# Token-half tails, split norm steps, no barriers and a w_out product ordered by mixer in a fused 4-layer forward pass

**Profiler page.** The page is one execution under the profiler, slowest core; times in us unless marked ns, Lnnn a source line. Parts: engine busy times, 40 slices in busy tenths (PEclk is TensorE's granted clock), DMA queues, the critical chain, the costliest instruction groups (busy, mean ns, idle before and its releaser), DMA issues. The chain is left out here.

```text
span 1793.3 us, 27055 instructions
## 1 busy us (share of the span) xinstructions
PE 1627.3 (91%) x11064; PEld 1494.6 (83%) x11064; DVE 1123.7 (63%) x1827; ACT 905.2 (50%) x1446; POOL 423.4 (24%) x273
## 2 busy tenths in 40 slices
PE   6999999999999888899979888799997979879998
PEld 6989999878998776899858677699986769769986
DVE  3667555546788566578955665477645656557763
ACT  5654445335444454544445565456644656446652
POOL 1242344232443100154310341002210143001220
PEclk8999999999999889999989889899998988889999
DMA  6332112136889331688942200645551310435550
GB/s 256 117 113 95 48 71 106 59 116 228 327 334 352 123 145 61 241 323 336 349 153 75 91 1 1 257 149 184 185 178 46 119 46 1 183 101 187 188 188 24
DMA packets 39691, 276.09 MB, mean 154 GB/s; under 512 B 4496, under 2 KB 4624, under 8 KB 8080
## 3 DMA queue, kind: packets, MB, share of 16 engines
q1 hardware_dynamic: 39568, 274.37, 41.7%
HBM read 273.31 MB, written 1.05 MB: 153 GB/s over the span
## 5 line engine op out<-in xcount | busy, mean ns | idle before, releaser
L506 ACT ACTIVATE wh<-ring 128x1024 fp32r<-128x1024 f32 (+4 forms) x428 | 439.0, 1028 | 551.4 <-PE ps L528 544.8
L514 DVE TENSOR_TENSOR wl<-ring,wh 128x1024 fp32r<-128x1024 f32 (+4 forms) x366 | 454.8, 1247 | 378.8 <-ACT wh L506 374.1
L526 PE MATMUL ps<-hTh,wh 128*128 128x256 f32 x1904 | 550.5, 289 | 9.5 <-DVE hTl L633 9.5
L527 PE MATMUL ps<-hTl,wh 128*128 128x256 f32 x1904 | 542.1, 285 | 0.0
L528 PE MATMUL ps<-hTh,wl 128*128 128x256 f32 x1904 | 541.6, 284 | 0.0
L526 PEld LDWEIGHTS ps<-hTh,wh 128*128 128x128 f32 x1904 | 366.4, 192 | 16.1 <-issue 10.8
L527 PEld LDWEIGHTS ps<-hTl,wh 128*128 128x128 f32 x1904 | 366.7, 193 | 0.0
L528 PEld LDWEIGHTS ps<-hTh,wl 128*128 128x128 f32 x1904 | 366.3, 192 | 0.0
L522 POOL TENSOR_TENSOR wl<-ring,wh 128x1024 fp32r<-128x1024 f32 x62 | 163.5, 2637 | 422.2 <-ACT wh L506 422.2
L532 PE MATMUL ps<-cst,arena 128*128 128x128 f32 x568 | 96.8, 310 | 69.1 <-ACT arena L590 52.4
L1328 DVE SCALAR_TENSOR_TENSOR arena<-arena 128x1024 f32<-128x1024 f32 x96 | 155.4, 1630 | 3.1 <-DMA arena<-in_ws 3.1
(11 more groups left out here) (438 smaller groups left out, 2415.6 us busy)
## 6 DMA issues: line engine op xcount, KB each, us to landing
ring<-in_ws SPq DMA_DIRECT2D x197, 1024.0 KB, 4.9
arena<-in_ws SPq DMA_DIRECT2D x48, 1024.0 KB, 8.3
ring<-in_ws SPq DMA_DIRECT2D x5, 768.0 KB, 4.3
ring<-in_ws SPq DMA_DIRECT2D x4, 512.0 KB, 3.5
cst<-in_cst SPq DMA_DIRECT2D x1, 1731.0 KB, 9.0
ring<-in_ws SPq DMA_DIRECT2D x2, 780.0 KB, 4.0
rowt<-in_rowp SPq DMA_DIRECT2D x2, 610.0 KB, 10.0
x_sb<-in_x SPq DMA_DIRECT2D x1, 1024.0 KB, 4.9
```

The costliest lines, as they stand in the source:

```text
L506: ac.act(unit_hl(u)[0], unit_src(u), ACT.Copy).then_inc(*W.a(("hi", u)))
L514: ve.tt(l, unit_src(u), h, OP.subtract).then_inc(*W.v(("lo", u)))
L526: pe.mm(o_, lh, rh, start=start, stop=False)
L527: pe.mm(o_, lh, rl, start=False, stop=False)
```

**Timings so far.**

| | before |
|---|---|
| median of 3 runs | 1794.7 us (1794.41 to 1795.9) |
| profiled execution, its own time | 1795.04 us |
| its span | 1793.3 us |
| mean granted clock of TensorE | 0.944 |
| TensorE (PE) busy | 1627.3 us, 91% |
| VectorE (DVE) busy | 1123.7 us, 63% |
| ScalarE (ACT) busy | 905.2 us, 50% |
| GpSimd (POOL) busy | 423.4 us, 24% |
| DMA | 276.09 MB, mean 154 GB/s |

**Computes.**

```python
def _rms_norm(x, g):  # x * rsqrt(mean(x*x) + eps) * g
...
# first block, in short
x = x + gdn(_rms_norm(x, norm_mix[0]))
x = x + ffn(_rms_norm(x, norm_ffn[0]))
x = x + mla(_rms_norm(x, norm_mix[1]))
x = x + ffn(_rms_norm(x, norm_ffn[1]))
x = _rms_norm(x, final_norm)
# second block, as in the reference
for l in range(DEPTH):
    mod = cond @ ada_w[l] + ada_b[l]
    sh1, sc1, g1, sh2, sc2, g2 = [m[:, None, :] for m in jnp.split(mod, 6, axis=-1)]
    h = _rms_norm(x, norm1_g[l]) * (1.0 + sc1) + sh1
    pa, pb, pc, pd = _split(h @ w_in[l], GROUP_COLS)
    ya = _rwkv7_mixer(pa, ...)
    yb = _diff_attn_mixer(pb, ...)
    yc = _spatial_gating_mixer(pc, ...)
    yd = _forgetting_attn_mixer(pd, ...)
    y = jnp.concatenate([ya, yb, yc, yd], axis=-1)
    x = x + g1 * (y @ w_out[l])
    h = _rms_norm(x, norm2_g[l]) * (1.0 + sc2) + sh2
    x = x + g2 * _conv_glu_ffn(h, ffn_up[l], ffn_conv[l], ffn_conv_b[l], ffn_down[l])
```

**Change tried.** The last three k tiles of every product of 1024 columns are taken together, piece by piece (`tail_N`), so that the first 128 tokens' sums end before the others; `close` orders the residual, squares and norm of the first half beside the second half's pieces. The norm works per token half, each half shared by VectorE (640 columns) and ScalarE (384), with an early `Sqrt` of one column. With a shift, ScalarE writes the full value, VectorE copies the high part, and VectorE and GpSimd take the low parts in turn. The final norm and the next norm are taken from the same x: its scale is worked out from both sums of squares, and x itself is written later by GpSimd. The barriers are dropped; a few marks stay for the transfers that need them. The transposes of the mixers' outputs and the products of w_out go in the order of the mixers (spatial gating, differential attention, forgetting attention, RWKV), amid the last five steps of RWKV. The first gate's row comes after them, the second's amid the FFN. The load of x and the store of the output are split, and some units' low parts change engine.

```diff
+WOK = (4, 5, 2, 3, 6, 7, 0, 1)
-        groups += [(f"wo{l}", pieces_N(f"wo{l}", 8), [1, 2, 3, 4, 5, 0]), ...
+        groups += [(f"wo{l}", pieces_N(f"wo{l}", 8, order=WOK), [1, 0, 2, 3]), ...
...
+        TAIL = 3
+        PIECES = ((0, 0), (0, 1), (1, 0), (1, 1))
...
+        def tail_N(pe, name, kt, banks, lh, ll, come, St):
+            for t, n in PIECES:
+                yield "tail", t, n
+                c, d = slice(128 * t, 128 * t + 128), cols_of(t, n)
+                for k in range(kt - TAIL, kt):
+                    u = UIX[name, k]
+                    if (t, n) == (0, 0):
+                        pe.wait_ge(*lo_done(u))
+                        for w_ in come(k):
+                            pe.wait_ge(*w_)
+                    hi, lo = unit_hl(u)
+                    m = mm3(pe, piece(banks, t, n), lh(k)[:, c], ll(k)[:, c], hi[:, 0, d], lo[:, 0, d], False, k == kt - 1)
+                    if (t, n) == (1, 1) and k < kt - 1:
+                        m.then_inc(*W.t(("used", u)))
+                m.then_inc(*St.t(("sum", t, n)))
...
         def norm_a(ac, n, at, gain, bias):
...
-            ac.act(xn[:, 0:1024], x3[:, 0, :], ACT.Copy, scale=STAT[:, 0:1]).then_inc(*N.a((n, "x0")))
+                c = slice(1024 * t + 640, 1024 * t + 1024)
+                ac.act(xn[:, c], zf[:, c] if n == 4 else x3[:, t, 640:1024], ACT.Copy, scale=STAT[:, t:t + 1]).then_inc(*N.a((n, "x", t)))
...
+                    ac.act(xn[:, 256 * (k % 4):256 * (k % 4) + 256], nbank(n, k), ACT.Identity, scale=gain[:, k:k + 1],
+                           bias=bias[:, k:k + 1]).then_inc(*N.a((n, "f", k)))
...
         def norm_v(ve, n, at, gain, bias):
...
-                        ve.ts(d, src, g, bias[:, kt:kt + 1], OP.mult, OP.add).then_inc(*N.v((n, "f", kt)))
-                        ve.wait_ge(*N.v[n, "f", kt])
-                        ve.tt(hTl[:, kt, :], d, hTh[:, kt, :], OP.subtract).then_inc(*N.v((n, "l", kt)))
+                    ve.cp(hTh[:, k, :], f).then_inc(*N.v((n, "h", k)))
+                    if k % 2 == 0:
+                        ve.wait_ge(*N.v[n, "h", k])
+                        ve.tt(hTl[:, k, :], f, hTh[:, k, :], OP.subtract).then_inc(*N.v((n, "l", k)))
+        def norm_p(po, n, at):
+            for k in range(1, 8, 2):
+                yield "k", k
+                po.wait_ge(*N.v[n, "h", k])
+                po.tt(hTl[:, k, :], arena[:, at + 256 * (k % 4):at + 256 * (k % 4) + 256], hTh[:, k, :], OP.subtract).then_inc(*N.p((n, "l", k)))
...
+        def final_p(po):
+            for t in range(2):
+                yield "x", t
+                po.wait_ge(*FN.v["rstd"])
...
+                po.tt(x3[:, t, :], z3[:, t, :], bc(ZSTAT[:, t:t + 1], [128, 1024]), OP.mult).then_inc(*FN.p(("x", t)))
...
-        BARRIERS = ["go", "f0", "mla", "f1", "fin", "mix0", "wo0", "g0", "mix1", "wo1"]
+        MARKS = ["go", "mla", "fin", "mix0"]
...
+        def close(tid, res, n, first):
+            nt, U = f"n{n}", UIX[first, 0]
+            z = (lambda t, m: of("fin", [("z", t, m)])) if n == 4 else (lambda t, m: [])
+            fm = lambda t: of("fin", [("mean", t)]) if n == 4 else []
+            r = lambda t, m: of(res, [(t, m)]) + z(t, m)
+            g = lambda t, m: of(tid, [("tail", t, m)])
+            return (of(nt, ["pre"]) + g(0, 0) + r(0, 0) + g(0, 1) + r(0, 1) + fm(0) + of(nt, [("mean", 0)] * (n != 4) + [("sqrt", 0), ("scale", 0)]) + g(1, 0) +
+                    [[("fill", U + 1)]] + r(1, 0) + g(1, 1) + of(nt, [("T", 0)]) + r(1, 1) + fm(1) +
+                    of(nt, [("mean", 1)] * (n != 4) + [("sqrt", 1), ("scale", 1), ("T", 1)]) + of(nt, [("k", k) for k in range(8)]) + [[("fill", U + 2)]])
...
-            plan_ += [[("bar", f"mix{l}")]]
...
-            plan_ += of(f"gr{l}0", range(2)) + weave((0, of(f"yt{l}", range(4))), (1.5, of(f"wo{l}", range(8)))) + of(f"rw_{l}", SUMS)
-            plan_ += [[("bar", f"wo{l}")]] + of(f"gr{l}1", range(2)) + norm_steps(5 + 2 * l)
+            wos, yts = of(f"wo{l}", range(8 - TAIL)), of(f"yt{l}", (2, 1, 3, 0))
+            plan_ += [yts[0], rest[0], yts[1], rest[1], wos[0], yts[2], rest[2], wos[1], rest[3], wos[2], rest[4], wos[3], yts[3], wos[4]]
+            plan_ += of(f"gr{l}0", range(2)) + close(f"wo{l}", f"rw_{l}", 5 + 2 * l, f"f{l + 2}u")
...
+                           (20.5, of(f"gr{l}1", range(2))), (2 * NF + 2.7, of(f"dn{s}", range(NF - TAIL))))
...
+        for t, n in PIECES:
+            plan_ += of("dn3", [("tail", t, n)]) + of("rf3", [(t, n)])
```

More of the change, by code:

```diff
@@ L272, in pieces_tok, with pieces_N @@
             yield ((key, blk), a_ // kp, kp * n, lambda ap, c0=a_ % kp, c=b_ - a_: ap[:, c0 * n:(c0 + c) * n].rearrange("p (k n) -> p k n", k=c), 0)
-    def pieces_N(key, kt, pool=0):
-        for k in range(kt):
+    def pieces_N(key, kt, pool=0, order=None):
+        for k in order or range(kt):
             yield ((key, k // 2), 0, SLOTW, lambda ap, k=k: ap[:, 1024 * (k % 2):1024 * (k % 2) + 1024].unsqueeze(1), pool)
@@ L311, in weight_units @@
             turn = loads[-1].slot + 1
+    for name in ("f0u", "mi0", "f1u", "win0", "f2u", "win1", "f3u"):
+        units[index[name, 1]].pool, units[index[name, 2]].pool = True, False
+    for name, n in (("go", 16), ("f0d", NF), ("f1d", NF)):
+        for i in range(n - 3, n):
+            units[index[name, i]].pool = False
     return loads, units, index
@@ L414, in build_program, with marks @@
         OWN = {"t": [s.t for s in STAGES], "a": [s.a for s in STAGES], "v": [s.v for s in STAGES], "p": [s.p for s in STAGES]}
[L416 to L420, removed]
+        def marks(kind):
+            for key in MARKS:
+                yield key
+                for s in OWN[kind]:
+                    s.at[key] = s.n
         def all_at(e, key):
@@ L425, in all_at @@
                     e.wait_ge(*s[key])
[L427 to L430, removed]
         plan = stream_plan()
@@ L493, in ring_s @@
                             sp.wait_ge(*s["end"])
+                    if gate == f"ry{l}":
+                        sp.wait_ge(*RW[l].t["y", 1])
                     if gate == f"sg{l}":
@@ L554, in unit_tok @@
             m.then_inc(*W.t(("used", u)))
[L556 to L569, removed]
-                m.then_inc(*W.t(("used", u)))
@@ L573, in sq_done, with unit_N @@
[L573 to L577, removed]
+        def unit_N(pe, name, kt, banks, lh, ll, come):
+            for k in range(kt - TAIL):
+                yield k
+                u = UIX[name, k]
+                pe.wait_ge(*lo_done(u))
+                for c in come(k):
+                    pe.wait_ge(*c)
+                hi, lo = unit_hl(u)
+                for t in range(2):
+                    c = slice(128 * t, 128 * t + 128)
+                    for n in range(2):
+                        d = slice(512 * n, 512 * n + 512)
+                        m = mm3(pe, psum[banks[2 * t + n]], lh(k)[:, c], ll(k)[:, c], hi[:, 0, d], lo[:, 0, d], k == 0, False)
+                m.then_inc(*W.t(("used", u)))
@@ new lines, in build_program, with nbank, sq_done @@
+        STAT, MEAN = small[:, 0:2], small[:, 12:14]
+        ZSQ, ZMEAN, ZSTAT = small[:, 640:644], small[:, 646:648], small[:, 648:650]
+        NBANKS = {n: (4, 5, 6, 7) if n == 1 else (0, 1, 4, 5) if n in (3, 5, 7) else (0, 1, 2, 3) for n in range(8)}
+        def nbank(n, k):
+            return psum[NBANKS[n][k % 4]][:, 256 * (k // 4):256 * (k // 4) + 256]
+        def sq_done(n, t, m):
+            return {0: N.a, 1: OP_.a, 2: F[0].a, 3: ML.a, 4: F[1].a, 5: L2[0].a, 6: F[2].a, 7: L2[1].a}[n]["sq", t, m]
@@ L590, in norm_a @@
-            ac.act(xn[:, 0:1024], x3[:, 0, :], ACT.Copy, scale=STAT[:, 0:1]).then_inc(*N.a((n, "x0")))
-            for k2 in range(4):
-                yield k2
-                ac.wait_ge(*N.t[n, k2])
-                ac.wait_ge(*DMA["col"]["col"])
[L595 to L601, removed]
+            if n:
+                yield "pre"
+                ac.wait_ge(*DMA["cst"]["cst"])
+                ac.act(small[:, 10:11], C["ones"][:, 0:1], ACT.Sqrt).then_inc(*N.a((n, "pre")))
@@ new lines, in norm_a @@
+            for t in range(2):
+                if n == 0:
+                    yield "sq", t
+                    ac.wait_ge(*DMA[f"x{t}"][t])
+                    for m in range(2):
+                        ac.act(xn[:, 1024 * t:1024 * t + 1024][:, cols_of(t, m)], x3[:, t, cols_of(t, m)], ACT.Square,
+                               accum_out=small[:, 4 + 2 * t + m:5 + 2 * t + m]).then_inc(*N.a(("sq", t, m)))
+                yield "sqrt", t
+                ac.wait_ge(*(FN.v["mean", t] if n == 4 else N.v[n, "mean", t]))
+                ac.wait_ge(*sq_done(n, t, 1))
+                src = (ZSQ if n == 4 else small[:, 4:8])[:, 1 + 2 * t:2 + 2 * t]
+                ac.act(STAT[:, t:t + 1], src, ACT.Sqrt, scale=1.0 / D, bias=MEAN[:, t:t + 1]).then_inc(*N.a((n, "sqrt", t)))
+                yield "scale", t
+                ac.wait_ge(*N.v[n, "rstd", t])
```

(125 more changed lines are left out.)

180 lines of the change are left out of this document (96 added, 84 removed).

**Outcome.** Change in run time: -2.9%.

| | before | after |
|---|---|---|
| median, four runs each | 1795.3 us (1794.41 to 1797.29) | 1744.7 us (1738.59 to 1749.0) |
| profiled execution: own time, span | 1795.04, 1793.3 us | 1741.18, 1739.4 us |
| mean granted clock of TensorE | 0.944 | 0.960 |
| TensorE busy | 1627.3 us | 1622.0 us |

The ratio of after to before is 0.9714 (95% interval 0.9678 to 0.975): 50.6 us less between the medians, 53.9 us less between the profiled spans. TensorE does the same 11,064 matrix instructions; what fell is the time in which it stands still.

The account below looks back on a forecast made before the run. The prediction took TensorE, busy for 91% of the span, to set the time. Terms for less standing still (16, 16, 6, 10, 6, 4 and 4 us) summed to 62 us, giving 1733 us, between 1705 and 1765.

Parts of the forecast that it names:

- The step that named the mechanism: Joins other than w_out's: first 128 tokens scaled beside the last quarter's products, two engines sharing the rest; 2 us for each of five.
- w_out's joins: After w_out, 12.1 us of waits go and the gate's 16 products (3.77 us each time) leave the join; 16 us together.
- The final norm: First block's final norm with its own pass over x: its wait should fall from 11.6 to about 5 us; 6 us.
- The other joins: First 128 tokens scaled beside the last quarter's products, 1,024 columns left for two engines; 2 us for each of five, 10 us.
- low halves with a shift: Products behind a norm wait 9.5 us for low halves; those with a shift lose one of two VectorE passes; 6 us.
- The end: After the last product, read as stopping at 1783.35 us: with quarters, three of four sums are done earlier; 4 us.
- The mixers' end: w_out products of finished mixers fill TensorE's idle time there, busy for 4.06 of 10 us; 8 us a layer, 16 us.
- Fewer stretches at half the clock: On TensorE, less standing still should also leave fewer half-clock stretches; 4 us.
- The strongest way against: w_out's early splits and transposes delay RWKV in both layers, held units starve every join's first products; 1805 us, slower 0.05.

**Why the prediction was right, and where its steps missed.**

The forecast was 1733 us, between 1705 and 1765, from a sum of 62 us. Measured were 1744.7 us and 50.6 us less than before; between the profiled executions, whose parts can be laid beside the terms, 53.9 us less.

A "join" here is the time from the end of a product of 1024 columns to the first product that uses the next norm. Joins 1 to 4 follow the gated delta net, FFN 0, MLA and FFN 1 (with the final norm), 5 and 7 the two w_out products, 6 and 8 FFN 2 and 3; join 8 ends with the kernel. A "stage" is the time between two joins.

**The main cause.** The kernel is faster because TensorE stands still for less time in the joins, where it awaits residual, squares and norm: they fell from 94.6 to 46.5 us in sum, 48.1 of the 53.9 us. Of what was undone alone, the last three k tiles taken piece by piece weigh most: with one tile instead of three the kernel took 1774.87 us, 30.2 us more than the change, and the joins 73.9 us. A piece's products then last 0.7 us. VectorE has 0.69 us of work for it in joins 1 to 3 and 1.4 us in joins 5 to 7, where a gate comes in, ScalarE has its square (0.73 us), and both have the first half's norm steps in between. So this work spills over the last product: the last add ends 2.45 us behind it in join 2 and 8.8 us in joins 5 and 7, instead of 0.7 and 3.3 us with three tiles, where a piece lasts 2.1 us. The tail does not explain all: in join 2, which fell by 5.1 us, 0.8 us is the earlier end of the squares, 1.9 us a table load for the square root (1.28 us) done ahead and a sum no longer needed, 0.7 us the shared scaling and 1.7 us that eight transposes at the full clock are left of sixteen at half. The table load and the shared scaling were not undone by themselves.

**The step that named the mechanism held by half.** The prediction said that the joins gain 2 us each since the first 128 tokens are scaled beside the last quarter's products and the rest is shared. With both halves' norm steps put behind the last residual the joins grew by 6.9 us, about 1 us each, but the kernel took 1745.21 us, the same: 4.9 us came back outside the joins, 1.7 of them in the first stage. So the early scaling, square root and transposes of the first half bought nothing that the time shows.

**The terms of the sum.**
- w_out's joins, 16 us for the lost waits and the moved row of the gate: the two gaps fell from 16.23 and 15.77 to 7.47 us, 17.1 us. The two rows named add up to 19.6 us (12.1 and twice 3.77), so 16 was an estimate below them. The waits did not go as a whole: TensorE now waits 4.4 us in each for the scaling. The gate's row did stand in the chain. Before, in join 7, the mean was ready at 1584.42 us, but the square root stood in ScalarE's order behind the gate's copies, which waited for the gate's products, and started at 1588.61 us:

```profile
1584.25 0.17 DVE L613 TENSOR_SCALAR small<-small 128x2 f32<-128x2 f32 x1
```

```profile
1588.12 0.60 ACT L2730 ACTIVATE arena<-ps 128x512 f32<-128x512 f32 x1 [1.03 <-PE ps L2723]
1588.61 0.20 ACT L588 ACTIVATE small<-small 128x2 f32<-128x2 f32 x1
```

- The final norm, 6 us: its gap fell from 15.83 to 7.22 us, 8.6 us.
- The other joins, 10 us at 2 us each for five, and 6 us for the low halves with a shift: only four such joins exist, 1, 2, 3 and 6, and they fell by 2.5, 5.1, 4.3 and 6.6 us, 18.5 us. The square root's table load of 1.28 us, which stood in joins 2, 3 and 6 (and in 4) but not in 1, was not in the sum. The products' waits for low halves with a shift fell from 9.5 to 4.1 us (2.9 for GpSimd's, 1.2 for VectorE's), 5.4 us, close to the 6.
- The end, 4 us: 7.82 to 3.90 us. The prediction read 1783.35 us as the end of the last product; that was the product of the first of the four sums, and the last one ended at 1785.44 us. The size came out all the same.
- The mixers' end, 16 us, mis-sized: the two stages fell by 7.5 and 3.3 us, 10.8 us. Only 5.94 us of the 10 us window had been idle, and the estimate counted 8 for each. With w_out put back behind RWKV the kernel took 1758.56 us, 13.9 us more, so the order is worth that much or less: a clock stretch is mixed in.
- Fewer stretches at half the clock, 4 us, came in another place. The mean granted clock rose from 0.944 to 0.960. As an estimate from the two traces, the starts of consecutive products and transposes that lie at half-speed distance (0.20 to 0.225 us instead of 0.11 to 0.12; with 512 columns 0.40 to 0.45 instead of 0.23) cost 54.9 us before and 58.2 us after inside the stages, and 10.8 us before and 2.1 us after inside the joins. So the stages gained nothing, and what was gained is part of the joins' 48.1 us.
- Not in the sum: the first stage became 4.3 us longer. Its first product starts 1.0 us later (17.7 against 16.7 us), as the transposes of the second token half must have gone by before the first high part is made (at 13.44 against 11.98 us); the half-speed products that follow last until 32.5 instead of 28.7 us. How much is due to the change stays open: the other six changed kernels, whose first stage differs at most in its last steps, took 414.1 to 416.0 us for it against 416.9, and the granted clock from 130 to 140 us was 0.66 here, 0.83 in four of them and 1.00 in two.

The sum was near because errors cancelled in part: the joins gave 6.1 us more than the 42 us counted for them, and the mixers' end, the clock and the first stage together 13.5 us less than theirs.

**Barriers.** Nothing was counted for them as such. A barrier of all engines in each of seven joins cost 7.6 us (1752.3 us) and 6.2 us in the gaps, about 1 us each: by then only the weights' split for the next product was under way. The barriers at the mixers' end were not put back.

**What is left open.** With one tile in the tail, the norm steps late, the seven barriers and w_out behind RWKV, all at once, the kernel took 1790.39 us, ratio to before 0.9987 (0.9965 to 1.001): order makes up 45.7 of the 50.6 us. What was kept there (shorter norm steps, the final norm taken with the next, the gates' rows moved, the output in pieces) left the gaps 11.3 us shorter than before; the medians show 5.3 us of it, and by the interval it may be nothing. Which of the kept parts counts was not measured. The strongest way against, that held units would starve the first products of a stage, did not come about: TensorE's waits for a weight's low part written by VectorE went from 3.0 to 3.2 us over the whole kernel.

**What to carry to other kernels.**

Where a long product is followed by a chain of adds and reductions, end its pieces one after the other, and let the tail be so long that a piece's products last longer than the slowest engine's work on a piece: here 2.1 us against 1.4 us, while with 0.7 us a piece 27.4 of the 48.1 us in the joins were lost. Before steps are moved beside the products, ask whether they are what is awaited last: here the first half's norm steps gave about 1 us a join and no time that could be measured. Look for one-off loads and for small work of other stages, as the gate's copies, that stand in the chain only by an engine's order. And read an idle window by its idle part, not by its length.

**What the runs showed of the hardware.**

**The clock picks between two courses in the same steps.** In the kernel whose second units are split by VectorE in joins 4 to 7, the end of the mixers ran 20 us at a granted clock of 0.50 in one layer and at 1.00 in the other, in one execution, with TensorE busy for 18.35 and 17.26 us of them; the stages took 210.2 and 199.5 us. A stretch of 17 to 24 us at half the clock at this place was in the executions of two more kernels (one tile in the tail, and w_out behind RWKV), and one of 3 to 7 us in that of the changed kernel. The changed kernel's own runs spread from 1738.59 to 1749.0 us, with mean granted clocks of 0.961 and 0.960 in the two shorter ones and 0.951 and 0.956 in the longer, while those of before stayed within 3 us. That fits with this and is not shown, as one execution of it was profiled. An effect of under 10 us in a mixer stage is therefore read with care.

**The record of the clock can miss a stretch.** In the changed kernel from 17 to 33 us the record says 1.00, yet fewer instructions went by than in the kernel before at 0.68. The kernel with barriers, which is the same there, did 75 in this window at a recorded 0.57. Before, and then after:

```profile
17.00:33.00 16.00, 16.00 (x99) 16.00 (x99) 4.89 (x6) 4.16 (x5) 2.34 (x1) 0.68 0.66 267
```

```profile
17.00:33.00 16.00, 15.33 (x73) 15.34 (x74) 4.20 (x5) 3.85 (x4) 2.64 (x1) 1.00 0.59 230
```

The same products from 29 to 32 us, before and after, with the mean ns of one behind the busy time:

```profile
L528 PE MATMUL ps<-hTh,wl 128*128 128x256 f32 x9 | 2.5, 281 | 0.0
```

```profile
L540 PE MATMUL ps<-hTh,wh 128*128 128x256 f32 x6 | 2.5, 415 | 0.0
```

The number of equal products in a window tells the speed where the record is in doubt. The Trainium skill (TensorE: Matmul & The Clock Gate, Part 1: The HAM clock gate) warns that these events were seen to be unreliable; the trace agrees.

**GpSimd holds up a VectorE operation with two SBUF inputs.** Beside a GpSimd subtraction of 2.44 us, VectorE's add of two SBUF operands took 2.12 instead of 0.69 us and ended 0.54 us behind it; with that GpSimd operation gone all sixteen took 0.69 us. In joins 1 to 3 the add has one input in PSUM, and beside GpSimd's subtraction of 1.83 to 2.35 us it kept its 0.69 us. Giving the subtraction to GpSimd still paid: with it on VectorE joins 4 to 7 were 0.8 to 1.1 us longer, which is too little to show in the kernel's time. The Trainium skill (SBUF — State Buffer, Who interferes with whom) says that a VectorE instruction with two SBUF inputs contends with a GpSimd instruction that reads SBUF, and one with at most one does not; the trace agrees with both halves.
